# A slot table from one-hot products with empty slots skipped, and constants, normalisation and projection in one program per engine

### Which function is being tuned?

```python
h = rmsnorm(x, norm_mix_g)
proj = h @ w_in                      # 1024 x (3*512 + 8 + 1024 + 1536 + 16 + 2*1024)
x = x + hybrid_mixer(h, ...)
h = rmsnorm(x, norm_ffn_g)
# hierarchical_moe: group top-1, then expert top-2 inside the group
expert_idx = g_idx * EXPERTS_PER_GROUP + e_local      # (T, 2)
gate = g_w * e_w
out = (silu(xb @ w1[e]) * (xb @ w3[e])) @ w2[e]       # for the tokens xb of expert e
y[t] = sum over its two experts of gate * out
out = rmsnorm(x + y, final_g)
```

### Which lines change?

The separate blocks for constants and normalisation are gone. Their steps, now in a class `Starting`, are called from the programs of the projection block, with one load per tile of 128 tokens. The first halves of projection blocks 0 and 1 are computed between the transposes of tiles 4 to 7, the small product comes behind both blocks, and all projection products are ordered by half of the tokens. In `route` the table is built on chip: one-hot matrices for slot and block, multiplied on TensorE. Empty slots get an index of 65536 or more, and gathers and scatters have a bounds check that skips them; the gather buffers are cleared once.

```diff
 # project(): the programs of the engines
+            for t in range(RING):
+                start.load(sp, t)
+            start.load_gain(sp)
+            for t in range(RING, start.AHEAD):
+                start.load(sp, t)
+            for s in range(RING):
+                sp.dma_start(w_raw[:, s, :, :], w_cols[:, :, parts[0][0] + s * P:parts[0][0] + (s + 1) * P]).then_inc(w_loaded[s], DMA)
+            for t in range(start.AHEAD, TT):
+                start.load(sp, t)
             decays.load(sp)
...
 # GpSimd
+            start.make_ident(pool)
             pool.memset(padded[:, :, 0:CONV - 1], 0.0).then_inc(pad_done, 1)
-            decays.gpsimd(pool)
+            decays.clear(pool)
+            start.apply_gain(pool, 1)
+            start.apply_gain(pool, 3)
+            rest(0, 0)
+            start.apply_gain(pool, 5)
+            rest(1, 1)
+            start.apply_gain(pool, 7)
+            decays.low(pool)
+            start.make_rest(pool)
...
 # TensorE
+            for t in range(start.AHEAD):
+                start.turn(pe, t)
+            for s in range(RING):
+                for piece in range(2):
+                    start.turn(pe, start.AHEAD + 2 * s + piece)
+                    if piece == 0:
+                        pe.wait_ge(w_lo_done, RING + s + 1)
+                        pe.wait_ge(start.lo_done, start.AHEAD)
+                    half(s, s, 0, range(piece * KT // 2, (piece + 1) * KT // 2))
+            pe.wait_ge(start.lo_done, TT)
+            for s in range(RING):
+                half(s, s, 1, range(KT)).then_inc(projected, 1)
             decays.product(pe, ps, h_hi, h_lo)
             for s in range(RING):
-                product(s, s)
+                product(RING + s, s)
...
 # ScalarE
+            start.warm(act)
+            for t in range(TT):
+                start.statistics(act, t)
+                if t > 0:
+                    start.high(act, t - 1)
+                if t in (3, 4):
+                    high(t - 3, t - 3, 0)
+            start.high(act, TT - 1)
             act.wait_ge(pad_done, 1)
             decays.high(act)
-            high(0, 0, 0)
-            high(1, 1, 0)
+            high(2, 0, 1)
...
 # VectorE
-            decays.sums(dve, ps)
+            for t in range(TT):
+                start.scale(dve, t)
+                if t > 0:
+                    start.low(dve, t - 1)
+            start.low(dve, TT - 1)
...
 # Starting: the new steps of a tile
+    def apply_gain(self, pool, t):
+        pool.wait_ge(self.gain_loaded, DMA)
+        pool.wait_ge(self.x_loaded[t], DMA)
+        if t >= RING:
+            pool.wait_ge(self.transposed, t - RING + 1)
+        pool.tensor_tensor(self.xn[:, t % RING, :], self.x_all[:, t, :], self.gain_row[:, :], ALU.mult).then_inc(self.gained, 1)
...
 # route(): GpSimd
-            pool.dma_start(slot_table.rearrange("(p b) a -> p (b a)", p=P), unused[:, :]).then_inc(cleared, DMA)
-            pool.wait_ge(cleared, DMA)
-            pool.wait_ge(slots_done, 1)
-            for k in range(TOPK):
-                for t in range(TT):
-                    pool.indirect_dma_start(out=slot_table, out_offset=bass.IndirectOffsetOnAxis(ap=slot_i[:, k, t:t + 1], axis=0),
-                                            in_=source[:, k, t:t + 1], in_offset=None).then_inc(scattered, DMA)
-            pool.wait_ge(scattered, TOPK * TT * DMA)
-            pool.dma_start(table[:, :], slot_table.rearrange("(b p) a -> p (b a)", p=P),
-                           allow_slow_non_contiguous=True).then_inc(table_loaded, DMA)
...
 # TensorE
+            pe.wait_ge(rows_ready, 1)
+            for j in range(TOPK * TT):
+                pe.matmul(ps[:, 2, 0:BLOCKS], at_slot[:, j, :], in_block_row[:, j, :], start=j == 0, stop=j == TOPK * TT - 1)
+            for j in range(TOPK * TT):
+                last = pe.matmul(ps[:, 3, 0:BLOCKS], at_slot[:, j, :], in_block_tile[:, j, :], start=j == 0,
+                                 stop=j == TOPK * TT - 1)
+            last.then_inc(table_ready, 1)
...
 # VectorE
+            dve.tensor_scalar(slot_at[:, :], flat_slots, P - 1, None, ALU.bitwise_and)
+            then(dve.tensor_scalar(block_at[:, :], flat_slots, 7, None, ALU.logical_shift_right))
+            dve.tensor_copy(slot_at_f[:, :], slot_at[:, :])
+            then(dve.tensor_copy(block_at_f[:, :], block_at[:, :]))
+            dve.tensor_tensor(at_slot[:, :, :], bc(slot_no[:, :], [P, TOPK * TT, P], 1),
+                              bc(slot_at_f[:, :], [P, TOPK * TT, P], 2), ALU.is_equal)
+            then(dve.tensor_tensor(in_block[:, :, :], bc(block_of[:, :], [P, TOPK * TT, BLOCKS], 1),
+                                   bc(block_at_f[:, :], [P, TOPK * TT, BLOCKS], 2), ALU.is_equal))
+            dve.tensor_scalar(in_block_row[:, :, :], in_block[:, :, :], row_no[:, 0:1], None, ALU.mult)
+            dve.tensor_tensor(in_block_tile[:, :, :], in_block[:, :, :], bc(tile_no[:, :], [P, TOPK * TT, BLOCKS], 2),
+                              ALU.mult).then_inc(rows_ready, 1)
...
 # experts(): GpSimd
                 pool.indirect_dma_start(out=x_rows[:, s, :], out_offset=None, in_=h2_rows,
-                                        in_offset=bass.IndirectOffsetOnAxis(ap=gather_src[:, n:n + 1], axis=0)).then_inc(gathered[s], DMA)
+                                        in_offset=bass.IndirectOffsetOnAxis(ap=gather_src[:, n:n + 1], axis=0),
+                                        bounds_check=SEQ - 1, oob_is_err=False).then_inc(gathered[s], DMA)
...
                 pool.indirect_dma_start(out=y_rows, out_offset=bass.IndirectOffsetOnAxis(ap=scatter_dst[:, n:n + 1], axis=0),
-                                        in_=y_out[:, s, :], in_offset=None).then_inc(scattered[s], DMA)
+                                        in_=y_out[:, s, :], in_offset=None, bounds_check=TOPK * SEQ - 1, oob_is_err=False).then_inc(scattered[s], DMA)
...
+            pool.memset(x_rows[:, :, :], 0.0).then_inc(x_cleared, 1)
+            pool.wait_ge(x_cleared, 1)
             for n in range(RING):
                 gather(n)
```

More of the change, by code:

```diff
@@ L109, in banks @@
     return ps[:, first:first + n, :].rearrange("p b c -> p (b c)")
[L112 to L145, removed]
@@ L148, in normalise_input, with __init__, small @@
-def normalise_input(nc, c, ps, x, gain, h_hi, h_lo, at):
-    LOADS = 4
-    with ExitStack() as ctx:
+class Starting:
+    AHEAD = 4
+    def __init__(self, nc, ctx, c, ps, x, gain, h_hi, h_lo, at):
         sb = Places(nc, at).sb
+        def small(name, shape, dt=F32):
+            return ctx.enter_context(nc.sbuf_tensor(name, shape, dt))
         def sem(name):
             return ctx.enter_context(nc.semaphore(name))
[L158 to L187, removed]
-            if t >= RING:
[L189 to L257, removed]
-            for t in range(TT):
[L259 to L265, removed]
@@ new lines, in __init__ @@
+        self.c, self.ps, self.h_hi, self.h_lo, self.gain = c, ps, h_hi, h_lo, gain
+        self.x_tiles = x[0].rearrange("(t p) d -> t p d", p=P)
+        self.x_all = sb("x_all", [P, TT, D])
+        self.gain_row = sb("gain_row", [P, D])
+        self.xn = sb("xn", [P, RING, D])
+        self.squares = sb("squares", [P, D], BF16)
+        self.eps = small("start_eps", [P, 1])
+        self.sum_sq = small("sum_sq", [P, TT])
+        self.root = small("root", [P, TT])
+        self.rstd = small("rstd", [P, TT])
@@ new lines, in __init__ @@
+        self.x_loaded = [sem(f"x_loaded{t}") for t in range(TT)]
+        self.gain_loaded = sem("gain_loaded")
+        self.filled = sem("const_filled")
+        self.ident_done = sem("ident_done")
+        self.selected = sem("const_selected")
+        self.eps_set = sem("start_eps_set")
+        self.warmed = sem("start_warmed")
+        self.squared = sem("squared")
+        self.root_done = sem("root_done")
+        self.rstd_done = sem("rstd_done")
+        self.gained = sem("gained")
+        self.xn_done = sem("xn_done")
@@ new lines, in __init__, with turned, load, load_gain @@
+        self.transposed = sem("transposed")
+        self.hi_done = sem("hi_done")
+        self.lo_done = sem("lo_done")
+    def turned(self, t):
+        first = 2 * t if t < self.AHEAD else 4 + 2 * (t % 2)
+        return banks(self.ps, first, 2), slice(t * P, (t + 1) * P)
+    def load(self, sp, t):
+        sp.dma_start(self.x_all[:, t, :], self.x_tiles[t]).then_inc(self.x_loaded[t], DMA)
+    def load_gain(self, sp):
+        sp.dma_start(self.gain_row[:, :], self.gain.to_broadcast([P, D])).then_inc(self.gain_loaded, DMA)
@@ new lines, in make_ident @@
+    def make_ident(self, pool):
+        c = self.c
+        pool.memset(self.eps[:, :], EPS).then_inc(self.eps_set, 1)
+        pool.memset(c.ident[:, :], 0.0)
+        pool.memset(c.ident_bf[:, :], 0.0).then_inc(self.filled, 1)
+        pool.wait_ge(self.filled, 1)
+        for m in (c.ident, c.ident_bf):
```

(154 more changed lines are left out.)

49 lines of the change are left out of this document (28 added, 21 removed).

### What does the profiler show before the change?

One profiled execution on the slowest core, in us unless ns is written; L12 is line 12 of the kernel. 1 busy time (PEld: TensorE's weight loads), 2 busy tenths in 40 slices (PEclk: granted clock), 3 DMA queues, 4 the chain that ended last, 5 costly groups with the idle time before them and its releaser, 6 DMA issues. The chain is left out here.

```text
span 2050.2 us, 21831 instructions
## 1 busy us (share of the span) xinstructions
PE 1715.6 (84%) x8022; PEld 1385.0 (68%) x8022; DVE 1074.8 (52%) x1032; ACT 847.4 (41%) x899; POOL 448.9 (22%) x252
## 2 busy tenths in 40 slices
PE   3999999999976767767779979907999999999960
PEld 2888888888865656644447858806888878778750
DVE  3111000003646666568863342238988888888846
ACT  5101112122235555432230022207877777777743
POOL 3112122222213133054524300031111111111100
PEclk7999999999987898878889989958999999999985
DMA  3112232222100000010123232139999999999946
GB/s 115 44 48 46 91 99 92 92 92 62 42 9 1 0 0 0 1 31 21 42 77 108 92 126 74 59 124 331 394 399 398 397 397 399 399 397 397 398 177 241
DMA packets 197377, 323.76 MB, mean 158 GB/s; under 512 B 24864, under 2 KB 94512, under 8 KB 197312
## 3 DMA queue, kind: packets, MB, share of 16 engines
q1 hardware_dynamic: 182688, 271.99, 37.4%
q0 software_dynamic: 9872, 33.62, 4.2%
q10 hardware_dynamic: 4752, 17.30, 2.1%
HBM read 285.06 MB, written 37.81 MB: 157 GB/s over the span
## 5 line engine op out<-in xcount | busy, mean ns | idle before, releaser
L2079 DVE TENSOR_TENSOR weights_lo<-weights_raw,weights_hi 128x2048 fp32r<-128x2048 f32 x192 | 435.6, 2290 | 79.4 <-ACT weights_hi L2020 76.9
L2020 ACT ACTIVATE weights_hi<-weights_raw 128x2048 fp32r<-128x2048 f32 x192 | 365.6, 1920 | 166.5 <-DMA weights_raw<-in_w 98.6
L272 PE MATMUL ps<-h_lo,w_hi 128*128 128x512 f32 x768 | 242.1, 396 | 0.0
L272 PE MATMUL ps<-h_hi,w_hi 128*128 128x512 f32 x768 | 241.9, 396 | 0.0
L272 PE MATMUL ps<-h_hi,w_lo 128*128 128x512 f32 x768 | 240.0, 393 | 0.0
L469 POOL TENSOR_TENSOR w_lo<-w_raw,w_hi 128x1024 fp32r<-128x1024 f32 x48 | 118.9, 2478 | 416.5 <-ACT w_hi L499 416.5
L574 DVE TENSOR_SCALAR mixed<-padded,taps,conv_bias 128x1024 f32<-128x1024 f32 x12 | 9.8, 813 | 326.1 <-ACT padded L506 326.1
L2000 POOL DMA_INDIRECT y_rows<-y_out,scatter_dst x32 | 61.4, 1919 | 489.8 <-ACT y_out L2033 489.8
L272 PEld LDWEIGHTS ps<-h_hi,w_lo 128*128 128x128 f32 x768 | 144.1, 188 | 35.9
L272 PEld LDWEIGHTS ps<-h_lo,w_hi 128*128 128x128 f32 x768 | 144.2, 188 | 35.3
L272 PEld LDWEIGHTS ps<-h_hi,w_hi 128*128 128x128 f32 x768 | 144.1, 188 | 33.8
(11 more groups left out here) (290 smaller groups left out, 2931.6 us busy)
## 6 DMA issues: line engine op xcount, KB each, us to landing
weights_raw<-in_w SPq DMA_DIRECT2D x384, 512.0 KB, 11.5
w_raw<-in_w_in SPq DMA_DIRECT2D x48, 512.0 KB, 3.9
gate_rows<-padded ACTq DMA_DIRECT2D x16, 512.0 KB, 2.6
gate<-gate_rows SPq DMA_DIRECT2D x16, 512.0 KB, 4.2
y_tile<-y_rows SPq DMA_DIRECT2D x8, 1024.0 KB, 7.6
x_all<-in_x SPq DMA_DIRECT2D x4, 1024.0 KB, 9.4
silu_z<-padded ACTq DMA_DIRECT2D x8, 512.0 KB, 2.7
z_chunk<-silu_z SPq DMA_DIRECT2D x8, 512.0 KB, 4.0
```

Of the source, the lines that this page charges most:

```text
L272: ins = pe.matmul(out[n], a, b[n], start=opens, stop=closes)
L2020: act.activation(weights.hi[:, s, :, :], weights.raw[:, r, :, :], ACT.Copy).then_inc(w_hi_done[s], 1)
L2079: dve.tensor_tensor(weights.lo[:, s, :, :], weights.raw[:, r, :, :], weights.hi[:, s, :, :].bitcast(F32), ALU.subtract).then_inc(w_lo_done ...
```

### How long did it take before?

| | |
|---|---|
| median of three runs | 2051.49 us |
| the profiled execution, by its own time | 2052.25 us |
| its span in the profile | 2050.2 us |
| TensorE (PE) busy | 1715.6 us, 84% |
| VectorE (DVE) busy | 1074.8 us, 52% |
| ScalarE (ACT) busy | 847.4 us, 41% |
| GpSimd (POOL) busy | 448.9 us, 22% |
| HBM read and written | 285.06 MB and 37.81 MB |

### What did the forecast say?

The prediction took TensorE to be what the end waits for in start, routing and experts. Gains of 25 + 17.5 - 1 + 12 = 53.5 us gave 1998 us, range 1986 to 2010 us.

### Faster or slower?

The edit saved 2.3% of the run time.

The changed kernel took 2003.87 us, median of four runs (2002.93 to 2004.37), against 2050.94 us before: a ratio of 0.9769, with a 95% interval of 0.9757 to 0.978. That is 47.1 us less; 1998 us had been forecast, with a range of 1986 to 2010 us.

What follows compares the result with a forecast made beforehand.

Steps and rivals of the forecast that it cites:

- The start, forecast at 25 us: Start: loads at once and 48 matmuls filling gaps between transposes save 25 us, range 20 to 31 us.
- I let the first product start near 20 us and the steady stream near 37 us: Start: first product assumed near 20 us instead of 48.98, steady stream near 37 instead of 62.13, partly at low clock.
- 2.5 us a tile for ScalarE and 2.35 us for each of GpSimd's passes: Start: work still needed, with GpSimd doing four gain products and two weight subtractions in one order.
- The routing, forecast at 17.5 us: Slot numbers to finished table: 30 us of GpSimd scatters and a reload become 12.5 us of compares and small matmuls.
- The passes of VectorE: Routing: compares of 2048 elements take 2.3 us, three passes of 768 some 3 us.
- 4.5 us for 32 small matmuls: Routing: an estimate within the 12.5 us from slot numbers to finished table.
- The experts, forecast at 12 us less 1 us: Experts: TensorE can give 12 us, range 6 to 16 us, from 10.4 us gather waits and the ends; clearing costs 1.
- The central argument: Experts: half the rows moved, 16.8 MB or 42 us of transfer, go away, but TensorE is already busy 391.89 of 400 us.
- clearing the gather buffer takes 1 us back: Clearing the gather buffer costs 1 us, subtracted from the summed gain.
- The danger named: Experts: bounds-checked gathers each 2 us longer, TensorE waiting for all 32, lose 64 us: 2074 us; chance of slower 0.02.

### Why the forecast held, and where its terms were off

The main cause of the measured 47 us is in three stages: 19.9 us in the start, 21.8 us in the routing, and 6.7 us in the experts, less 0.8 us before the last stage. The forecast had 25, 17.5, 12 less 1, and nothing, together 53.5 us. Direction and range held and the mechanisms were the right ones, but the closeness of the total is in part luck: 5.1 us too much for the start, 4.3 us too much for the experts and 0.8 us left out stand against 4.3 us too little for the routing. The start fell just under its own range of 20 to 31 us, and the routing had been given none.

**The start, forecast at 25 us, gave 19.9 us.** The mechanism was right: early loads, and products that fill the gaps between the transposes of the input tiles. With these products put behind all transposes attention began 12.5 us later, so that 7.4 us of the 19.9 us are left for the earlier loads, the dropped stage borders and what else is new in the start; and with the old start put back alone the kernel took 2024.49 us instead of 2003.87 us. The term that was mis-sized is "I let the first product start near 20 us and the steady stream near 37 us": they came at 27.83 us and 42.69 us. The forecast had counted 2.5 us a tile for ScalarE and 2.35 us for each of GpSimd's passes, and put at nothing, without a reason, what GpSimd's passes and VectorE's scalings do to each other. They do not overlap: VectorE's scaling that began 0.03 us after a gain product took 3.38 us instead of 1.28 us, and a 0.75 us scaling beside GpSimd's weight subtraction took 2.79 us. With the gain products moved to VectorE the first product came at 23.40 us, and the steady stream (38.64 us) and attention 4.05 us earlier. Of the 5.7 us by which the stream missed the forecast 1.6 us are left, which were not isolated; in that kernel two scalings still met GpSimd's weight subtractions and took 1.9 us each.

The Trainium skill, "SBUF — State Buffer", section "SBUF: two separate sides", has GpSimd share one port pair with a VectorE instruction in a two-port mode, or with one that has two SBUF inputs if GpSimd's reads SBUF; the pair is an exclusive lock, held for the whole instruction. The trace agrees: the VectorE scaling stretched to 3.38 us ended 1.07 us after GpSimd's gain product, and in the kernel with all gain products on VectorE a VectorE subtraction with one input in PSUM, begun 0.04 us before a GpSimd subtraction of 2.37 us, took its usual 1.21 us.

**The routing, forecast at 17.5 us, gave 21.8 us.** The passes of VectorE were sized well (2.29 us for 2048 elements, forecast 2.3 us). The term that was mis-sized is the estimate of 4.5 us for 32 small matmuls, which came from no measured row; they took 1.5 us, about 0.05 us each, which is 3 us of the 4 us missed in this sum. From slot numbers to table it was 8.55 us instead of the forecast 12.5 us. Nothing of this came from skipping: with all empty slots moved again the routing took 27.77 us, against 27.41 us.

**The experts, forecast at 12 us less 1 us, gave 6.7 us.** The central argument held: half of the gathered and scattered bytes went away (GpSimd's queue moved 16.80 instead of 33.62 MB), which is 42 us of transfer, and only 9.9 us of the stream came of it, since for half of the stream the transfers did not hold TensorE up: up to the sixteenth expert both kernels took 17.7 us an expert, and only behind it the kernel before took about 18.4 us. With the empty slots moved again the stream from first to last product was 8.5 us longer, and TensorE's waits for gathered rows were 12.3 us instead of 4.7 us. The 12 us assumed that these waits (10.4 us before) vanish and that the ends give something; 4.7 us of them stayed. The other 4.4 us that the stream gained on the kernel before are shorter busy time of TensorE for the same 2673 matmuls (567.4 instead of 571.8 us); their cause stays open. The other term that was mis-sized is "clearing the gather buffer takes 1 us back". The clearing lasts 1.80 us, but it also pushes the first gather under VectorE's weight subtractions (2.60 us of writing instead of about 1 us), and the first expert product came 3.2 us later. With the clearing done in the routing stage those 3.15 us came back, and 1.7 us went into the routing, where the clearing held up a small VectorE copy (1.86 instead of 0.18 us).

**The danger named, that each bounds-checked gather costs TensorE 2 us,** did not come. In the stream a gather is written out in 1.02 us with the check and in 0.96 us without. A scatter that meets no VectorE subtraction of two SBUF tensors takes 0.98 us with the check and 0.95 us without. That most scatters take 1.47 us now and took 1.98 us before is no effect of the skipping on the writing: the subtraction beside them ends 0.59 us behind the scatter's beginning now and ended 1.14 us behind it before.

**The step to the last stage, forecast at nothing, took 0.8 us more.** The 0.95 us clearing of the overflow stage's buffer, which runs although no overflow block is used, fits that, but was not taken out alone; with all rows moved and this clearing gone too the step was 13.22 us, against 13.96 us with it and 13.19 us before.

### What carries over to other kernels?

When transfers are cut in a stage where DMA and matmul are both near full, the price is mainly what the matmul engine waits for them, not their bytes divided by the rate: 42 us of transfer were worth 8.5 to 9.9 us here. An average over the stage hides that its first half took the same time in both kernels and gained nothing. Before giving GpSimd a share of VectorE's work, or clearing a buffer "where GpSimd idles", look at what VectorE runs at that time: a scaling or copy within SBUF, or a subtraction of two SBUF tensors, stood still beside GpSimd here or held it up, while a subtraction with one input in PSUM did not. Durations from a profile in which the two ran one at a time do not hold side by side. Matmuls that are needed anyway and fill the gaps of a start are worth nearly their full time when TensorE is not what holds up the chain of tiles: 36 of them moved out of the gaps cost 12.5 us, 8.4 us at their steady pace and the rest by a later and slower beginning.

### What did the runs show of the hardware?

A GpSimd clearing of 1.80 us stretched a VectorE copy of 32 elements from 0.18 to 1.86 us, ending within 0.04 us of it. GpSimd can also be the one that waits: its gain product that began at 25.03 us beside a VectorE scaling took 3.34 us instead of 2.34 us.

Writing out an indirect gather or scatter of 128 rows takes about 1 us alone, and longer beside VectorE's subtraction of two 128x2048 tensors that both lie in SBUF. Timelines of one scatter in the changed kernel and of one before the change:

```profile
1913.69 2.29 DVE L2160 TENSOR_TENSOR weights_lo<-weights_raw,weights_hi 128x2048 fp32r<-128x2048 f32 x1 [0.24 <-ACT weights_hi L2101]
...
1915.39 1.45 POOL L2079 DMA_INDIRECT y_rows<-y_out,scatter_dst  x1 [14.79 <-ACT y_out L2114]
```

```profile
1925.98 2.29 DVE L2079 TENSOR_TENSOR weights_lo<-weights_raw,weights_hi 128x2048 fp32r<-128x2048 f32 x1 [0.27 <-ACT weights_hi L2020]
...
1927.13 1.98 POOL L2000 DMA_INDIRECT y_rows<-y_out,scatter_dst  x1 [15.26 <-ACT y_out L2033]
```

They end 0.86 and 0.84 us after the subtraction does (1916.84 less 1915.98, and 1929.11 less 1928.27 us), and the others of the stream 0.84 to 0.90 us after it; the last two scatters, which meet no such subtraction, take 0.98 us in the changed kernel and 0.95 us before. The gathers do the same: the second one before the change took 3.04 us and ended 0.83 us after the subtraction that it met, the first one in the changed kernel took 2.60 us and ended 1.1 us after it. A gather that begins beside a subtraction with one input in PSUM takes 1.02 us. The Trainium skill, "SBUF — State Buffer", section "Who interferes with whom", infers that a subtraction of two SBUF tensors leaves the writing of descriptors alone; for these indirect transfers the rows speak against that, and the measurement decides.

Matmuls of bf16 with 128 rows and 48 columns, 16 in a row into one bank, took 0.05 us each.
